# Expert blocks of 128 rows against paired chunks of 64 rows, and delta heads with two against three tiles in flight

## The edit

Experts: chunks of 64 rows. Every expert has a first chunk of its own; rows beyond 64 go to 16 overflow chunks, whose weights are loaded only where they are used. Two chunks stand side by side: one for columns 0 to 63 of the array, one for 64 to 127, each with its own weights streaming past it, 512 wide; 24 such pairs a layer, the overflow pairs after every second pair. The weights of a partition are read as contiguous 8 KB. The hidden values are transposed on TensorE before the down product. The weights of the first four chunks are requested before the norm and the routing. There are no barriers between pairs.

Delta heads: three tiles in flight instead of two, with one PSUM bank each. The bank is used first for the transposes and the product of k and q, which ScalarE copies out, and then for the rest.

The modulation rows of the second block move from SBUF to memory, and are read back where they are used.

```diff
-NBLK = -(-((2 * S - N_EXPERTS) // P + N_EXPERTS) // 8) * 8
+ROWS = 64
+NOVER = -(-(2 * S // (ROWS + 1)) // 2) * 2
+NROWS = (N_EXPERTS + NOVER) * ROWS
...
+        self.WG = [w[:].rearrange("p a f -> p (a f)").rearrange("p (g i f) -> p g i f", g=2, f=HID) for w in c.W]
+        self.WD = [sb(c, st, "WD", [P, 2, D]) for _ in range(self.SLOTS)]
+        self.XB = [sb(c, st, "XB", [P, D]) for _ in range(3)]
+        self.XT = [sb(c, st, "XT", [P, ND, P]) for _ in range(2)]
+        self.SG, self.H, self.HB = (sb(c, st, n, [P, HID]) for n in ("SG", "H", "HB"))
+        self.YB = [sb(c, st, "YB", [P, D]) for _ in range(2)]
+        self.w = [A[n].rearrange("l e d f -> (l e d) f") for n in ("w_exp_gate", "w_exp_up", "w_exp_down")]
+        self.scattered = (layer + 1) * 2 * NT * 16
+        over = iter(range(N_EXPERTS, N_EXPERTS + NOVER, 2))
+        self.blocks = []
+        for e in range(0, N_EXPERTS, 2):
+            self.blocks.append(e)
+            if e % 4 == 2:
+                self.blocks.append(next(over))
+        self.n = len(self.blocks)
...
+    def load_up(self, k):
+        c, sp, e, j = self.c, self.c.sp, self.chunk(k), k % self.SLOTS
+        kw = {}
+        if e >= N_EXPERTS:
+            o = e - N_EXPERTS
+            kw = dict(cond=sp.value_load(self.R.some[0:1, ds(o, 1)], min_val=0, max_val=1))
+            e = sp.value_load(self.R.expert[0:1, ds(o, 1)], min_val=0, max_val=N_EXPERTS - 1)
+        rows = ds(self.layer * (N_EXPERTS * D) + e * D, D)
+        for g in range(2):
+            sp.dma_start(self.WG[j][:, g, :, :], self.w[g][rows, :].rearrange("(p i) f -> p i f", i=ND),
+                         **kw).then_inc(*c.w_in[j].up())
+
+    def load_down(self, k):
+        c, sp, e, j = self.c, self.c.sp, self.chunk(k), k % self.SLOTS
+        kw = {}
+        if e >= N_EXPERTS:
+            o = e - N_EXPERTS
+            kw = dict(cond=sp.value_load(self.R.some[0:1, ds(o, 1)], min_val=0, max_val=1))
+            e = sp.value_load(self.R.expert[0:1, ds(o, 1)], min_val=0, max_val=N_EXPERTS - 1)
+        rows = ds(self.layer * (N_EXPERTS * HID) + e * HID, HID)
+        sp.dma_start(self.WD[j][:], self.w[2][rows, :].rearrange("(i p) f -> p i f", p=P), **kw).then_inc(*c.wd_in[j].up())
+
+    def load_rows(self, n):
+        self.c.sp.dma_start(self.XB[n % 3][:], self.XS[ds(self.blocks[n] * ROWS, P), :]).then_inc(*self.c.xb_in[n % 3].up())
+
+    def load_first(self):
+        for k in range(self.SLOTS):
+            self.load_up(k)
+            self.load_down(k)
...
+    def sync(self, s):
+        c, sp = self.c, self.c.sp
+        sp.wait_ge(c.scattered, self.scattered)
+        for n in range(3):
+            self.load_rows(n)
+        for n in range(self.n):
+            if n + 3 < self.n:
+                sp.wait_ge(s.turned, n + 1)
+                self.load_rows(n + 3)
+            if n + 2 < self.n:
+                sp.wait_ge(s.up_summed, n + 1)
+                for k in range(2 * n + 4, 2 * n + 6):
+                    self.load_up(k)
+                sp.wait_ge(s.down_summed, 2 * n + 2)
+                for k in range(2 * n + 4, 2 * n + 6):
+                    self.load_down(k)
+            sp.wait_ge(s.y_copied, 2 * n + 2)
+            sp.dma_start(self.YS[ds(self.blocks[n] * ROWS, P), :], self.YB[n % 2][:]).then_inc(s.y_stored[n % 2], 16)
...
+    def turn_pe(self, s, n):
+        c, pe = self.c, self.c.pe
+        pe.wait_ge(*c.xb_in[n % 3].next())
+        if n:
+            pe.wait_ge(s.xt_made, 2 * n)
+        for i in range(ND):
+            t = pe.transpose(c.PS[i // 4][:, (i % 4) * P:(i % 4 + 1) * P], self.XB[n % 3][:, i:D:ND], c.ident[:])
         t.then_inc(s.turned, 1)
+
+    def up_pe(self, s, n):
+        c, pe = self.c, self.c.pe
+        js = [(2 * n + h) % self.SLOTS for h in range(2)]
+        for j in js:
+            pe.wait_ge(*c.w_in[j].next(2))
         pe.wait_ge(s.xt_made, 2 * n + 2)
         if n >= 2:
+            pe.wait_ge(s.hidden, n - 1)
+        for i in range(ND):
+            for h, j in enumerate(js):
+                t = pe.matmul(c.PS[2 + n % 2][h * ROWS:(h + 1) * ROWS, :], self.XT[n % 2][:, i, h * ROWS:(h + 1) * ROWS],
+                              self.WG[j][:, :, i, :], start=(i == 0), stop=(i == ND - 1))
         t.then_inc(s.up_summed, 1)
+
+    def hidden_pe(self, s, n):
+        c, pe = self.c, self.c.pe
         pe.wait_ge(s.hidden, n + 1)
+        if n:
+            pe.wait_ge(s.hb_made, n)
+        for q in range(2):
+            t = pe.transpose(c.PS[4][:, q * P:(q + 1) * P], self.H[:, q * P:(q + 1) * P], c.ident[:])
+        t.then_inc(s.h_turned, 1)
+
+    def down_pe(self, s, n):
+        c, pe = self.c, self.c.pe
+        js = [(2 * n + h) % self.SLOTS for h in range(2)]
+        for j in js:
+            pe.wait_ge(*c.wd_in[j].next())
+        pe.wait_ge(s.hb_made, n + 1)
+        if n:
+            pe.wait_ge(s.y_copied, 2 * n)
         for col in range(2):
             for q in range(2):
+                for h, j in enumerate(js):
+                    t = pe.matmul(c.PS[5 + col][h * ROWS:(h + 1) * ROWS, :],
+                                  self.HB[:, q * P + h * ROWS:q * P + (h + 1) * ROWS],
+                                  self.WD[j][:, q, col * BANK:(col + 1) * BANK], start=(q == 0), stop=(q == 1))
             t.then_inc(s.down_summed, 1)
...
+    def tensor(self, s):
+        self.turn_pe(s, 0)
+        for n in range(self.n):
+            if n + 1 < self.n:
+                self.turn_pe(s, n + 1)
+            self.up_pe(s, n)
+            if n:
+                self.down_pe(s, n - 1)
+            self.hidden_pe(s, n)
+        self.down_pe(s, self.n - 1)
...
-        g = sb(c, outer, "g", [P, ND])
+        g, g8 = sb(c, outer, "g", [P, ND]), sb(c, outer, "g8", [P, ND])
+        experts = Experts(c, outer, R, xn, g8, XS, YS, A, layer)
+        experts.load_first()
         with ExitStack() as st:
             n = c.signals("gain_landed")
             short_vectors(c, c.sp, g[:], vec("g_ffn", layer)).then_inc(n.gain_landed, 16)
-            norm_to_columns(c, st, c.X, NT, c.HT, g, xn=xn, ready=(n.gain_landed, 16))
+            short_vectors(c, c.sp, g8[:], A["g_ffn"][layer:layer + 1, :]
+                          .rearrange("a (p i) -> p (a i)", i=ND)).then_inc(n.gain_landed, 16)
+            norm_to_columns(c, st, c.X, NT, c.HT, g, xn=xn, ready=(n.gain_landed, 32))
             route(c, st, R, flat("w_router_group")[rows_l, :], A["b_router_group"][layer:layer + 1, :],
                   flat("w_router_expert")[rows_l, :], A["b_router_expert"][layer:layer + 1, :])
-        with ExitStack() as st:
-            experts(c, st, R, xn, g, XS, YS, A["w_exp_gate"].rearrange("l e d f -> (l e d) f"),
-                    A["w_exp_up"].rearrange("l e d f -> (l e d) f"),
-                    A["w_exp_down"].rearrange("l e d f -> (l e d) f"), layer)
+        experts.build()
...
-SLOTS = 2
+SLOTS = 3
...
-    SCALAR = "eg decay scaled y1 y2 y3 y4 y5 wu"
+    SCALAR = "scaled eg decay y1 y2 y3 y4 y5 wu"
     VECTOR = "gates spread md cut triangle sub1 sub2 sub3 sub4 sub5"
-    TENSOR = "sums by_token products y1 t1 y2 t2 y3 t3 y4 t4 y5 t5 wu"
+    TENSOR = "by_token sums products y1 t1 y2 t2 y3 t3 y4 t4 y5 t5 wu"
...
-            big = [sb(c, st, "work", [P, 4, P])[:] if j < 2 else c.W[3][:, k * 2 + j - 2, :]
+            big = [sb(c, st, "work", [P, 4, P])[:] if j < 2 or k == 2 else c.W[3][:, k * 2 + j - 2, :]
                    .rearrange("p (a f) -> p a f", a=4) for j in range(4)]
             gates = sb(c, st, "gbc", [P, 4, P])[:]
             small = [sb(c, st, "small", [P, 2, P])[:] for _ in range(5)]
             self.work.append([*big, gates, small[0], small[1], [small[2], small[3]], small[4]])
+        self.QKR = [sb(c, st, "QKR", [P, P]) for _ in range(SLOTS)]
...
+            a.wait_ge(*te.at("by_token", r))
+            for d in range(2):
+                a.activation(self.KD[i][:, d, :], ps[:, 0:P], ACT.Copy, scale=c.kd[:, i, col[d]])
+                a.activation(SCL[:, d, :], ps[:, 0:P], ACT.Copy, scale=c.be[:, i, col[d]])
+                t = a.activation(SCL[:, 2 + d, :], ps[:, P:2 * P], ACT.Copy, scale=c.beta[:, i, col[d]])
+            if i < NT:
+                t = a.activation(self.QKR[slot][:], ps[:, 2 * P:3 * P], ACT.Copy)
+            t.then_inc(*sc.up("scaled"))
...
+            if r:
+                pe.wait_ge(*sc.at("wu", r - 1))
+            pe.transpose(ps[:, 0:P], kt, c.ident[:])
+            t = pe.transpose(ps[:, P:2 * P], vt, c.ident[:])
+            if i < NT:
+                t = pe.matmul(ps[:, 2 * P:3 * P], kt, self.QN[:, i * P:(i + 1) * P], start=True, stop=True)
+            t.then_inc(*te.up("by_token"))
+            yield
             yield
             yield
             pe.wait_ge(*ve.at("gates", r))
+            pe.wait_ge(*sc.at("scaled", r))
             for d in range(2):
-                pe.matmul(pa[:, d * P:(d + 1) * P], GBC[:, d, :], c.CS[:, d, :], start=True, stop=True)
```

(166 more changed lines are left out.)

111 lines of the change are left out of this document (55 added, 56 removed).

## The program it belongs to

```python
# mixture of experts, per layer: 1024 (token, expert) pairs, sorted by expert
hid = jax.nn.silu(xb @ w_gate[e]) * (xb @ w_up[e])   # 1024 -> 256
y   = hid @ w_down[e]                                # 256 -> 1024
# delta net, per head and chunk of 64 tokens
m   = where(strict, (k * beta) @ k.T * decay, 0)
sol = triangular_solve(I + m, [v * beta, k * beta * exp(gc)])
# then, chunk after chunk
v_new = u_c - w_c @ S
o_c   = qd_c @ S + qk_c @ v_new
S     = tot * S + kd_c.T @ v_new
```

## Baseline

| what | value |
|---|---|
| time, median of 3 runs (range) | 7829.19 us (7826.17 to 7831.03) |
| profiled execution: its own time / its span | 7818.58 / 7816.8 us |
| TensorE busy | 6108.1 us (78%) |
| VectorE busy | 2626.0 us (34%) |
| ScalarE busy | 1241.6 us (16%) |
| GpSimd busy | 570.7 us (7%) |
| moved by DMA | 1026.78 MB, 131 GB/s over the span |
| granted TensorE clock, mean | 0.858 of full speed |

### One profiled run, no edit

The page is one execution under the profiler, slowest core; times in us unless marked ns, Lnnn a source line. Parts: engine busy times, 40 slices in busy tenths (PEclk is TensorE's granted clock), DMA queues, the critical chain, the costliest instruction groups (busy, mean ns, idle before and its releaser), DMA issues. The chain is left out here.

```text
span 7816.8 us, 62455 instructions
## 1 busy us (share of the span) xinstructions
PE 6108.1 (78%) x24197; PEld 3810.3 (49%) x24197; DVE 2626.0 (34%) x5604; ACT 1241.6 (16%) x2410; POOL 570.7 (7%) x607
## 2 busy tenths in 40 slices
PE   6867687678675876698985777777778987899998
PEld 2333566433334764254534555555563555554443
DVE  0052111100521111100004555555551786544333
ACT  0042001100410111000002333332320113100000
POOL 0000000000000000000001111111110001212211
PEclk9978788888787988899996777777779998999999
DMA  6201677332017773522221000000003636897775
GB/s 217 71 25 65 239 278 278 140 108 68 19 66 269 279 271 115 192 78 94 73 83 32 19 19 19 19 19 16 6 18 112 134 99 195 246 258 255 283 279 202
DMA packets 625975, 1026.78 MB, mean 131 GB/s; under 512 B 59665, under 2 KB 412945, under 8 KB 619921
## 3 DMA queue, kind: packets, MB, share of 16 engines
q1 hardware_dynamic: 543232, 850.80, 33.2%
q0 software_dynamic: 41472, 151.01, 5.8%
q10 hardware_dynamic: 40976, 20.97, 0.9%
HBM read 845.47 MB, written 177.21 MB: 131 GB/s over the span
## 5 line engine op out<-in xcount | busy, mean ns | idle before, releaser
L291 PE MATMUL PS<-HT,W 128*128 128x512 f32 x1792 | 793.2, 603 | 95.2 <-PEq L107 95.2
L2580 PE MATMUL PS<-HT,UT 128*128 128x384 f32 x2048 | 681.9, 494 | 9.9 <-DVE UT L2712 9.9
L2612 PE MATMUL PS<-W,room 128*128 128x512 f32 x1536 | 661.1, 593 | 3.3 <-DVE room L2793 3.3
L1062 PE MATMUL PS<-XT,W 128*128 128x128 f32 x5120 | 596.2, 278 | 7.8 <-ACT YB L1108 7.8
L291 PEld LDWEIGHTS PS<-HT,W 128*128 128x128 f32 x1792 | 346.4, 194 | 523.2 <-issue 521.7
L1062 PEld LDWEIGHTS PS<-XT,W 128*128 128x128 f32 x5120 | 584.3, 194 | 22.9 <-issue 15.8
L2580 PEld LDWEIGHTS PS<-HT,UT 128*128 128x128 f32 x2048 | 395.9, 195 | 282.0 <-issue 16.5
L313 DVE COPY stage<-PS 128x512 f32<-128x512 f32 (+1 forms) x102 | 63.5, 623 | 1382.4 <-PE PS L291 949.6
L2612 PEld LDWEIGHTS PS<-W,room 128*128 128x128 f32 x1536 | 292.3, 190 | 371.9 <-issue 371.7
L288 PE MATMUL PS<-W,HT 128*128 128x512 f32 x896 | 392.9, 601 | 34.6 <-PEq L107 34.6
L1053 PE MATMUL PS<-ident,XB 128*128 128x128 f32 x640 | 98.6, 310 | 283.1 <-PEq L107 167.8
(11 more groups left out here) (468 smaller groups left out, 8893.2 us busy)
## 6 DMA issues: line engine op xcount, KB each, us to landing
W<-in_w_in SPq DMA_DIRECT2D x42, 2048.0 KB, 8.6
W<-in_w_exp_gate SPq DMA_DIRECT2D x80, 1024.0 KB, 6.6
W<-in_w_exp_up SPq DMA_DIRECT2D x80, 1024.0 KB, 9.3
WD<-in_w_exp_down SPq DMA_DIRECT2D x80, 1024.0 KB, 11.2
W<-in_expert_u SPq DMA_DIRECT2D x512, 128.0 KB, 8.7
W<-in_expert_v SPq DMA_DIRECT2D x32, 2048.0 KB, 9.0
XB<-XS SPq DMA_DIRECT2D x80, 512.0 KB, 10.1
YS<-YB SPq DMA_DIRECT2D x80, 512.0 KB, 9.8
```

What stands on the lines that cost most here:

```text
L291: t = pe.matmul(ps, c.W[n][:, d, m * P:(m + 1) * P], h[:, d, 0:width], start=(d == 0), stop=(d == ND - 1))
L1062: t = pe.matmul(c.PS[4 * k + 2][:, m * P:(m + 1) * P], c.W[j][:, d, m * P:(m + 1) * P], XT[k][:, d, :], start=(d == 0), stop=(d == ND - 1))
L2580: t = pe.matmul(c.PS[e % 2][:, 0:self.DENSE], self.UT[e % self.AHEAD][:, d, :], c.HT[:, d, P:S], start=(d == 0), stop=(d == ND - 1))
L2612: t = pe.matmul(c.PS[2 * tt + col][:], self.GE[n % 3][:, q, (tt - 1) * P:tt * P], self.V[n % 2][:, q, col * BANK:(col + 1) * BANK], start= ...
```

## On the chip

Faster: a run takes 5.2% less time than it did.

The changed kernel takes 7421.44 us (7416.07 to 7423.44) against 7828.24 us (7826.17 to 7831.03) before: 407 us less, a ratio of 0.9479 with a 95% interval of 0.9463 to 0.9495.

A forecast was written before the change was run, and what follows sets the result against it. The prediction took the DMA engines to bound the expert stage, with TensorE off the path. From 7829 us it took 190 for the experts and 110 for the delta heads: 7529 us, predicted 7530, range 7390 to 7720 us.

The forecast's parts named there:

- the experts 190 us: Expert stage of both layers: pairs of 64-row chunks instead of 40 blocks save 95 us a layer, 190 in all.
- the delta heads 110: Delta heads: two rounds of three tiles replace three of two, saving some 14 us a head, 110 over eight heads.
- Do the halves overlap?: Paired expert products: without overlap, pairs cost 23 us of TensorE, 560 us in all; about 7,900 us if delta rounds also grow.
- TensorE leaves the path, the DMA engines bound the stage: Expert stage: TensorE needs about 14 us a pair, 330 us a layer, so the DMA engines bound it at 460 us.
- 140 MB at about 300 GB/s, 460 us: Expert stage's DMA traffic: 32 experts, some overflow chunks of 3.1 MB and 24 times 1 MB of rows, instead of 168 MB.
- 95 us off each layer: Expert stage: the saving taken per layer from a stage of about 570 us, giving 190 us in all.
- The early load: Weights requested before the norm gain little, because the norm's small loads queue behind them.
- 14 us off the rounds of a head: Delta heads: one round fewer, with rounds of about 65 us, so some 14 us less a head.
- The modulation rows that now travel through memory: Second block's modulation rows, moved from SBUF to memory: claimed to cost a few us.

## Afterwards

### Why the prediction was right, and where its sum was not

The forecast was 7530 us, faster, in a range from 7390 to 7720; 7421 us was measured. The direction and the range held. It gave the experts 190 us and the delta heads 110; it was 335 and 68. The two errors have opposite signs, so the sum is nearer to the measured time than the experts' part alone would be: that is luck.

**The main cause of the 407 us is that the changed kernel drops work and waiting that the old expert loop did not need.** Two changes to the old kernel, which pair nothing, show what these are worth. No expert has more than 64 rows with these inputs, so 8 of its 40 blocks of 128 rows in each layer were empty, and their weights were loaded for nothing. With these left out it took 7584.3 us, 240 us less. With the barriers between its turns of 8 blocks gone as well it took 7444.8 us, another 140 us less. The new expert part alone brought the kernel to 7489.1 us. It drops the useless loads and the barriers too, but ends 44 us above the unpaired loop. So for these inputs pairing as it was built, with the wider weight reads and the early load that come with it, added nothing net. Whether it would add something without the gaps told below was not run. The split between empty blocks and barriers depends on the order in which they are taken out: 8 fewer blocks are also one barrier fewer in each layer, so about 41 of the 240 us are barriers (two, at 20.7 us of waiting each).

**Do the halves overlap? Yes.** The forecast feared most that two products on different columns of the array would not run together, with the time at 7,900 us. Alternating, 32 records take 7.09 us and start 0.216 us apart (6.91 us to the start of the next group); within one half records start 0.43 us apart at the same clock (0.447 us on average in the kernel before). A pair of experts costs 12.2 us of TensorE where one block cost 11.6 us at full clock. The Trainium skill, "TensorE: Matmul & The Clock Gate", part 3, says that tiles on distinct columns run at the same time and gives 2.38 times for three tiles of 32 columns; this trace agrees, with 2.0 times for two of 64. Ordering the same products half after half, which loses a part of the overlap, cost 109 us and had TensorE busy 93% of the time.

**"TensorE leaves the path, the DMA engines bound the stage": right in kind, but not the whole.** Each pair with weights starts some 5 us late, and loading 50 MB more in each layer cost 74 us in all. But the stage does not run at the DMA engines' full rate: they are 79% busy in it (315 GB/s from 900 to 1200 us), and most of the rest is time in which nothing is requested. The forecast had no such term.

**The term that was mis-sized is that of the bytes: 140 MB at about 300 GB/s, 460 us, from which 95 us off each layer were taken.** The stage took 395 us including the start of the gather, 175 us less than the 570 of before. There were no overflow chunks, so it was 32 loads of weights (101 MB) and 24 times 1 MB of rows, 126 MB. At 300 GB/s the 14 MB too many are 47 us. Its bytes over its time are 126 MB / 395 us = 319 GB/s, which is another 25 us. And the sum itself is loose: 140 MB at 300 GB/s are 467 us, and 570 - 460 is 110, of which 95 were taken without a reason given. The 300 GB/s is the old stage's average (168 MB / 570 us = 295 GB/s by the same count), with its barriers in it; the forecast did not name them, though they were 83 us of TensorE's waiting in the first layer.

**Where the rest of the new loop's room went.** With a full queue the changed kernel moves 416 GB/s over 5 us, and with every chunk's weights loaded it moved 406 GB/s over 100 us. 126 MB at 406 GB/s would be 310 us (an estimate from these two numbers), 85 less than it took. Around each of the eight empty overflow pairs of a layer the DMA engines move next to nothing for some 10 us in 50, about 80 us a layer. Most of such a gap, some 7 us, is SyncE's order of requests: the buffers of the next loads are free at 1003.1 us, but these loads stand behind those that are skipped and behind a store, and go out at 1010.5. Loading useless weights in those places cost only 37 us a layer instead of 124, because they fill the gaps. A loop without the gaps was not run.

**The early load gained nothing, where the forecast had it gain little.** The norm in front of the experts began at 805.6 us instead of 770.1, because its small gains queued behind 12.6 MB of weights, and the first expert activation came at 894.7 us instead of 890.1. No run leaves the early load out alone.

**Delta heads: right in kind, too large by 40 us.** The forecast took 14 us off the rounds of a head and left the rest of the head as it was. The tile part did fall by 13.9 us in the first head (135.2 to 121.3) and by 12.3 in the last. But the rest, from the last tile to the next head's load, grew from about 69 to about 72 us, so that the head fell by 10.2 us on average (204.5 to 194.3), some 80 us over eight; why it grew was not tested. With two tiles in flight in the new order a head took 211.2 us, against 204.1 with two in the old order and two banks each. So the third tile is worth 17 us a head, and the new order with one bank a tile takes 7 back. Some 10 us more go outside the heads. From the first transposed expert weights of the last stage to the end it is 1745 us instead of 1739 in the kernel with the experts alone. The modulation rows that now travel through memory are hardly the cause of these 6 us: the run with two tiles in flight has them too, and takes 1739. What the cause is stays open.

### What to carry to other kernels

Before making a padded loop cheaper per step, count the steps that hold data and those that only load weights; and time the loop without its barriers. That took one line and two lines here, and together they gave more than a rewritten stage. A forecast from bytes needs two terms: the rate of a full queue, and the time in which nothing is requested. A stage's mean hides both: here 319 GB/s is 406 with gaps. When a step is skipped, the requests behind it should not have to wait for what the skipped one would have waited for. One more tile in flight in half the banks paid here, net of a longer chain.

### What the runs showed of the hardware that was not expected

- Two float32 products of 64 columns each, 512 wide, overlap fully when they alternate (0.22 us a record against 0.43 within one half at the same clock). In program order half after half, the products at the seam still overlap: up and down products 0.06 us apart, and 16.9 us a pair, where a strict sequence would need some 22 (an estimate: 48 records at 0.43 us and 1.5 us of transposes).
- With the queue full and the gate and up weights read in contiguous 8 KB, weights and rows came at 403 to 406 GB/s over 100 us. In pieces of 1 KB they came at 374 GB/s in the 10 us behind a barrier, and at 360 to 364 GB/s over 100 us in the loop without barriers, where TensorE was full as well. The layout was not changed alone.
- Behind a barrier between turns, TensorE had nothing to do for some 20 us and its granted clock fell to 0.50, the lower level (1.2 GHz). Without the barriers it was busy 100 of 100 us and stayed at 1.00 (2.4 GHz), with the DMA engines full at the same time.
